# Hymba block on one core: the four q/k/v weight block sums moved from VectorE to accumulating transfers of GpSimd

**Profiler page.** One profiled execution on the slowest core, in us unless ns is written; L12 is line 12 of the kernel. 1 busy time (PEld: TensorE's weight loads), 2 busy tenths in 40 slices (PEclk: granted clock), 3 DMA queues, 4 the chain that ended last, 5 costly groups with the idle time before them and its releaser, 6 DMA issues.

```text
span 1843.8 us, 24805 instructions
## 1 busy us (share of the span) xinstructions
PE 1821.1 (99%) x9322; PEld 1526.7 (83%) x9322; DVE 1275.2 (69%) x1625; ACT 741.3 (40%) x1278; POOL 150.3 (8%) x162
## 2 busy tenths in 40 slices
PE   9999899999999999999999999999999999999998
PEld 7788899888888888888888888888887888888887
DVE  8879777855468877676777767676776756454564
ACT  7776566753345322323234232323223222232342
POOL 1111222210100000000000000000000000000244
PEclk9999999999999999999999999999999999999999
DMA  6886744345576323332335423333235664534755
GB/s 234 294 317 259 261 190 158 105 148 216 193 286 234 126 87 114 117 108 85 101 112 179 149 85 108 118 98 102 85 108 175 261 223 168 189 128 176 247 203 190
DMA packets 134324, 310.78 MB, mean 169 GB/s; under 512 B 6384, under 2 KB 85232, under 8 KB 121072
## 3 DMA queue, kind: packets, MB, share of 16 engines
q1 hardware_dynamic: 134256, 309.90, 48.1%
HBM read 207.64 MB, written 102.24 MB: 168 GB/s over the span
## 4 chain that ended last, share of the span: by engine, by line
PE 75%; DVE 2%; issue 0%; POOL 0%; ACT 0%; DVEq 0%; POOLq 0%
PE T L2016 7%; PE T L2017 7%; PE T L2018 7%; PE ZB L2347 4%; PE ZB L2348 4%; PE ZB L2349 4%; PE T L2348 4%; PE T L2347 4%; PE T L2349 4%; PE S L2348 3%; PE S L2347 3%; PE S L2349 3%; PE ZA L2347 3%; PE ZA L2348 3%; PE ZA L2349 3%; PE ZA L2018 1%
## 5 line engine op out<-in xcount | busy, mean ns | idle before, releaser
L2016 PE MATMUL T<-tb_hi,sb_hi 128*128 128x512 f32 x616 | 239.9, 390 | 1.5 <-DVE sb_lo L1902 1.2
L2018 PE MATMUL T<-tb_hi,sb_lo 128*128 128x512 f32 x616 | 239.7, 389 | 0.0
L2017 PE MATMUL T<-tb_lo,sb_hi 128*128 128x512 f32 x616 | 239.6, 389 | 0.0
L1191 ACT ACTIVATE sb_hi<-sb_raw 128x1408 fp32r<-128x1408 f32 x56 | 77.4, 1381 | 291.0 <-PE T L2018 276.1
L1765 DVE TENSOR_TENSOR t_lo<-t_raw,t_hi 128x1024 fp32r<-128x1024 f32 (+1 forms) x126 | 169.0, 1397 | 0.1
L2347 PE MATMUL ZB<-s_hi,t_hi 128*128 128x512 f32 x352 | 137.1, 389 | 1.1 <-DVE t_lo L1765 1.1
L2016 PEld LDWEIGHTS T<-tb_hi,sb_hi 128*128 128x128 f32 x616 | 115.6, 188 | 26.6 <-issue 2.1
L2347 PE MATMUL T<-s_hi,t_hi 128*128 128x512 f32 x352 | 137.0, 389 | 0.0
L2348 PE MATMUL ZB<-s_lo,t_hi 128*128 128x512 f32 x352 | 137.0, 389 | 0.0
L2349 PE MATMUL T<-s_hi,t_lo 128*128 128x512 f32 x352 | 136.9, 389 | 0.0
L2349 PE MATMUL ZB<-s_hi,t_lo 128*128 128x512 f32 x352 | 136.9, 389 | 0.0
(11 more groups left out here) (310 smaller groups left out, 4278.3 us busy)
## 6 DMA issues: line engine op xcount, KB each, us to landing
t_raw<-w_gu SPq DMA_DIRECT2D x42, 1024.0 KB, 4.7
act_d<-ac SPq DMA_DIRECT2D x22, 1792.0 KB, 8.0
sb_raw<-act_d SPq DMA_DIRECT2D x56, 704.0 KB, 4.0
h_d<-quarters SPq DMA_DIRECT2D x8, 1792.0 KB, 6.6
s_raw<-h_d SPq DMA_DIRECT2D x14, 1024.0 KB, 6.2
lb_hi<-hl_d SPq DMA_DIRECT2D x6, 1792.0 KB, 7.3
lb_lo<-hl_d SPq DMA_DIRECT2D x6, 1792.0 KB, 11.4
tb_raw<-w_dn SPq DMA_DIRECT2D x6, 1536.0 KB, 6.4
```

The source lines that it names most:

```text
L1191: e.activation(sb_hi[it % 2][:, :, :], sb_raw[it % 2][:, :, :], ACT.Copy).then_inc(sb_hi_done, 1)
L2016: e.matmul(out_ap, lhi, rhi, start=start, stop=False)
L2017: e.matmul(out_ap, lhi, rlo, start=False, stop=False)
L2018: return e.matmul(out_ap, llo, rhi, start=False, stop=stop)
```

**Old kernel.**

| | before |
|---|---|
| median of 3 runs | 1845.7 us (1845.24 to 1845.72) |
| the profiled execution | 1845.63 us |
| its span, first to last instruction | 1843.8 us |
| PE busy | 1821.1 us (99%) |
| DVE busy | 1275.2 us (69%) |
| ACT busy | 741.3 us (40%) |
| POOL busy | 150.3 us (8%) |
| mean granted TensorE clock | 0.999 |

**Computes.**

```python
h = rms_norm(x, norm_mix_pre)
z = h @ w_in          # columns: q 512, k 128, v 128, u 512, v' 512
a = window_sink_attention(rope(q), rope(k), v)
s = spatial_gating(gelu(u), gelu(v'))     # per block of 128 positions
x = x + rms_norm(concat(rms_norm(a), rms_norm(s)) @ w_out)
x = x + rms_norm(swiglu(rms_norm(x)))
```

**Patch.** The four subtractions leave VectorE. ScalarE writes the negative of a block, and GpSimd issues transfers that add to what lies in SBUF (`accum_op=ALU.add`):

- At the end of pair 6's list ScalarE negates B12 in place and writes -B11 to `wq_r1`. GpSimd then adds B22 from memory to the first (R3) and B12 from memory to the second (R1). It waits for both, and for lo(0), and adds R3 from SBUF to B11 in its place, which gives R2.
- Behind hi(5) ScalarE writes -R2 to `wq_raw[6]`, and GpSimd adds B21 from memory (R4).
- ScalarE's hi(1) and hi(3) wait for the first two transfers (`wq_added >= 32`), hi(2) for the third (48), hi(6) for the fourth (64). hi(2) moves behind `gelu_v(7, 1)`.
- In GpSimd's list the first three transfers stand ahead of `rstd_v(7, 1)`, with the waits; the fourth stands behind `rstd_v(7, 0)` and ahead of `rms_B(7)`.
- In VectorE's list lo(0) moves behind `uv_u2(7)` and `gate(6, 1)`, and `norm_stats(7, 1)` ahead of `uv_upper(7)`.
- In SyncE's queue `lb_hi` of pair 1 waits for the third negation (`w_made >= 7`, the -R2) and lo(2); `cs` comes behind it, after lo(3), and ahead of the stores of pair 6.

`w_sum` is renamed `w_made`. The core of the diff:

```diff
@@ sync
-            e.wait_ge(w_sum, 4 + 3)
-            e.dma_start(cs[:, :, :], rope).then_inc(cs_in, 16)
-            e.wait_ge(w_sum, 4 + 4)
+            e.wait_ge(w_made, 4 + 3)
             e.wait_ge(w_split, 9 + 3)
             load_hl_hi(1)
+            e.wait_ge(w_split, 9 + 4)
+            e.dma_start(cs[:, :, :], rope).then_inc(cs_in, 16)
             store_mixB(NP - 2)
-            e.wait_ge(w_sum, 4 + 4)
             e.wait_ge(w_split, 9 + 6)
             load_hl_lo(1)
@@ gpsimd
+            def add_wq(dst, src):
+                e.dma_start(dst[:, :, :], src, accum_op=ALU.add).then_inc(wq_added, 16)
+
...
+                if j + 1 == NP:
+                    e.wait_ge(w_made, 4 + 1)
+                    add_wq(wq_in[B12], w_qkv[B22, :, :, :])
+                    e.wait_ge(w_made, 4 + 2)
+                    add_wq(wq_r1, w_qkv[B12, :, :, :])
+                    e.wait_ge(wq_added, 32)
+                    e.wait_ge(w_split, 9 + 1)
+                    add_wq(wq_in[B11], wq_in[B12][:, :, :])
                 rstd_v(j, 1)
                 if j + 1 == NP:
                     rms_B(j - 1)
                 rstd_v(j, 0)
+            e.wait_ge(w_made, 4 + 3)
+            add_wq(wq_raw[6], w_qkv[B21, :, :, :])
             rms_B(NP - 1)
@@ scalar
+                    e.wait_ge(wq_added, {R1: 32, R2: 48, R3: 32, R4: 64}[t])
...
+            def wq_negative(dst, src):
+                e.activation(dst[:, :, :], src[:, :, :], ACT.Copy, scale=-1.0).then_inc(w_made, 1)
...
                 gelu_v(j, 1)
                 if not ahead:
+                    wq_hi_part(2)
                     wq_hi_part(3)
...
                 gelu_v(j, 0)
+                if j == NP - 2:
+                    e.wait_ge(w_in_loaded[B12], 32)
+                    wq_negative(wq_in[B12], wq_in[B12])
+                    e.wait_ge(in_done, 7 * (NP - 1))
+                    e.wait_ge(w_in_loaded[B11], 32)
+                    wq_negative(wq_r1, wq_in[B11])
                 if not ahead:
                     wq_hi_part(5)
+                    e.wait_ge(in_done, 7 * NP)
+                    e.wait_ge(wq_added, 48)
+                    wq_negative(wq_raw[6], wq_in[B11])
                 gelu_u(j, 1)
@@ vector
-                if not ahead:
-                    wq_sum(R1)
-                    wq_lo_part(0)
-                    wq_sum(R2)
                 uv_u2(j)
                 if j > 2:
                     gate(j - 1, 1)
+                if not ahead:
+                    wq_lo_part(0)
                 uv_u3(j)
...
                     wq_lo_part(1)
-                    wq_sum(R3)
                 gate(j - 1, 0)
...
+                    norm_stats(j, 1)
                     uv_upper(j)
-                    norm_stats(j, 1)
                     wq_lo_part(2)
                     normed(j, 1)
                     uv_lower(j)
-                    wq_sum(R4)
                     wq_lo_part(3)
```

More of the change, by code:

```diff
@@ L88, in build_kernel @@
     wq_in = {q: at(f"wq_in{q}", kb, [HK, ZQ]) for q, kb in ((B22, 8), (B21, 0), (B12, 60), (B11, 22))}
-    wq_r1, wq_r2 = at("wq_r1", 16, [HK, ZQ]), at("wq_r2", 22, [HK, ZQ])
+    wq_r1 = at("wq_r1", 16, [HK, ZQ])
     xa_raw = [at(f"xa_raw{i}", w_at[5 + i] + 12, [2, Q]) for i in range(2)]
@@ L205, in build_kernel @@
     xq_scaled, lsum_done, lhi_done, lsplit = sem("xq_scaled"), sem("lsum_done"), sem("lhi_done"), sem("lsplit")
-    w_sum, w_hi_done, w_split = sem("w_sum"), sem("w_hi_done"), sem("w_split")
+    w_made, w_hi_done, w_split = sem("w_made"), sem("w_hi_done"), sem("w_split")
+    wq_added = sem("wq_added")
     hl_out, norm_step = sem("hl_out"), sem("norm_step")
@@ L248, in build_kernel, with wq_src @@
     yf_done, out_done, x1r_in, out_stored = sem("yf_done"), sem("out_done"), pair("x1r_in"), sem("out_stored")
+    def wq_src(t):
+        return {R1: wq_r1, R2: wq_in[B11], R3: wq_in[B12], R4: wq_raw[6]}[t] if t >= R3 else wq_in[t]
     def rows(t):
@@ L760, in uv_copy @@
                 if j == 1:
-                    e.wait_ge(w_sum, 1)
+                    e.wait_ge(w_made, 1)
                 e.activation((bp1, bp5)[c][:, :], GU[j % 2][c], ACT.Copy).then_inc(in_copied, 1)
@@ L789, in gelu_v @@
                     e.wait_ge(w_split, 2)
-                    e.wait_ge(w_sum, 4)
+                    e.wait_ge(w_made, 4)
                     e.activation(dst[:, :], GU[0][1 + par], ACT.Gelu, scale=r).then_inc(gel_done, 1)
@@ L811, in wq_hi_part @@
                 if t < R3:
-                    src = wq_in[t]
-                    e.wait_ge(w_in_loaded[t], 32 if t != B11 else 32)
-                else:
-                    src = {R1: wq_r1, R2: wq_r2}[t] if t in (R1, R2) else wq_raw[i]
-                    e.wait_ge(w_sum, 4 + {R1: 1, R2: 2, R3: 3, R4: 4}[t])
+                    e.wait_ge(w_in_loaded[t], 32)
+                else:
+                    e.wait_ge(wq_added, {R1: 32, R2: 48, R3: 32, R4: 64}[t])
+                src = wq_src(t)
                 e.activation(wq_hi[i][:, :, :], src[:, :, :], ACT.Copy).then_inc(w_hi_done, 1)
+            def wq_negative(dst, src):
+                e.activation(dst[:, :, :], src[:, :, :], ACT.Copy, scale=-1.0).then_inc(w_made, 1)
             e.preload_act_table(ACT.Gelu)
@@ L835, in _ @@
             scale_xq(1)
-            e.wait_ge(w_sum, 1)
+            e.wait_ge(w_made, 1)
             wu_hi_part(1, wu_raw[1])
             left_hi(1, 0)
-            e.wait_ge(w_sum, 2)
+            e.wait_ge(w_made, 2)
             wu_hi_part(2, wu_raw[2])
@@ L843, in _ @@
             stats_x(0)
-            e.wait_ge(w_sum, 3)
+            e.wait_ge(w_made, 3)
             wu_hi_part(6, wu_raw[6])
             uv_copy(1, 0)
-            e.wait_ge(w_sum, 4)
+            e.wait_ge(w_made, 4)
             wu_hi_part(3, wu_raw[3])
@@ L889, in _ @@
                     wq_hi_part(1)
-                    wq_hi_part(2)
                 if ahead:
@@ L1283, in wu_sum @@
                             wu_lo_part(5, wu_b22, 4)
-                    ins.then_inc(w_sum, 1)
+                    ins.then_inc(w_made, 1)
                 if i == 2:
                     e.wait_ge(w_in_loaded[B22], 16)
-                    e.wait_ge(w_sum, 1)
+                    e.wait_ge(w_made, 1)
                     e.tensor_tensor(wu_raw[2][:, :, :], wu_b22[:, :, :], wu_raw[1][:, :, :],
-                                    ALU.subtract).then_inc(w_sum, 1)
+                                    ALU.subtract).then_inc(w_made, 1)
                 if i == 3:
-                    e.tensor_tensor(wu_raw[3][:, :, :], wu_b22[:, :, :], wu_b12[:, :, :], ALU.subtract).then_inc(w_sum, 1)
+                    e.tensor_tensor(wu_raw[3][:, :, :], wu_b22[:, :, :], wu_b12[:, :, :], ALU.subtract).then_inc(w_made, 1)
                 if i == 6:
                     e.wait_ge(w_in_loaded[B21], 16)
-                    e.wait_ge(w_sum, 2)
+                    e.wait_ge(w_made, 2)
                     e.wait_ge(in_done, 3)
                     e.tensor_tensor(wu_raw[6][:, :, :], wu_b21[:, :, :], wu_raw[2][:, :, :],
-                                    ALU.subtract).then_inc(w_sum, 1)
+                                    ALU.subtract).then_inc(w_made, 1)
             def gate(j, par):
@@ L1364, in uv_lower @@
                 e.tensor_tensor(bv21[:, :], GU[j % 2][3], bu2[:, :], ALU.add).then_inc(v21_first, 1)
[L1366 to L1388, removed]
             def wq_lo_part(i):
                 t = UP_PRODUCTS[i][1]
-                src = wq_in[t] if t < R3 else {R1: wq_r1, R2: wq_r2}[t] if t in (R1, R2) else wq_raw[i]
+                src = wq_src(t)
                 e.wait_ge(w_hi_done, 9 + i + 1)
```

**Outcome.** The edit cost 0.79% of the run time.

The changed kernel takes 1860.13 us (median of 4 runs, 1859.54 to 1860.56) against 1845.47 (4 runs, 1845.03 to 1845.72): a ratio of 1.0079, 95% interval 1.0067 to 1.0091, or 14.7 us more. The profiled execution after took 1860.56 us, its span is 1858.8. Forecast was 1856.5 with a range of 1847 to 1866: the sign and the place were right, and one term was taken at half its size.

What follows compares the result with a forecast made beforehand. Product 6 was taken to wait on the last sum, `lb_hi`, store, gate(7, 1), lo(6); shifts of 4.7 (`lb_hi`), 2.5 (`cs`) and 3.7 (fourth transfer) sum to 10.9 us on 1845.63, giving 1856.5, range 1847 to 1866.

Steps and rivals of the forecast that it cites:

- The rotation behind it: From product 6 to the transposes of `turn_qk(0)`: 6.83 us, so a shift of product 6 shifts all that follows.
- The first two transfers: GpSimd's adding transfers for R3 and R1: both landed at 177.7, bounds 174.7 and 186.6.
- cost nothing: Two early negations on ScalarE, 1.49 us each, fit its idle 3.08 us and end near 168.5.
- The third transfer: GpSimd's adding transfer that makes R2: ready at 183.5, bounds 178.5 and 197.5, with 1.0 taken for the issue.
- ScalarE from R2 on: ScalarE's work from hi(2) to the third negation: 10.3 us without a gap, ending at 193.8, so `lb_hi` +4.7 us.
- the value of 1.5: Bytes an adding transfer moves, relative to a plain copy: two reads and one write, 1.18 MB.
- `cs`: Load now between `lb_hi` and the stores in SP's queue: +2.5 us (1.9 to 2.5) for the store gate(7, 1) awaits.
- The fourth transfer: R4's adding transfer beside `lb_hi`, `cs` and the store: +3.7 us; bounds 0 and 3.7, 7.4 at triple bytes.
- The clock: PE at 1.2 GHz after idling ahead of product 6: at most 1.8 us; 0 taken, 1.8 kept for the range.
- The relief counts: Rival: transfers in time, only VectorE's 2.92 us of PE waits go, 1842.7; chance of same 0.23, faster 0.04.
- Heavier transfers: Rival: adding triples the bytes, shift 28.6 us, 1874; chance 0.13 together with held GpSimd issues.
- the held issue: Rival: two GpSimd issues each held for one VectorE operation of 1.75 us, adding 3.5: 1860; within the shared 0.13.

Runs made afterwards that it cites:

- e1: The kernel before, with the load of `cs` moved behind `lb_hi` and ahead of pair 6's stores; 1847.61 us against 1844.95, ratio 1.0014.
- e3: The changed kernel, R4 made by one subtraction of VectorE ahead of lo(3), without the third negation and fourth transfer; 1852.39 us, ratio 1.0039 to the kernel before.
- e4: The changed kernel, pair 6's stores put ahead of `lb_hi` and its wait in SyncE's queue; 1858.90 us, ratio 1.0076 to the kernel before.
- e2: The changed kernel with its four GpSimd transfers as plain copies, additions left out; 1851.86 us, ratio 1.0039 to the kernel before.
- e5: The kernel before, only R4 made by ScalarE's negation and GpSimd's adding transfer, three sums staying on VectorE; 1851.83 us against 1845.48, ratio 1.0032.
- e6: The kernel before without the four VectorE sums, plain blocks in their place and a plain load for R4's; 1842.56 us, ratio 0.9984.

**Why the prediction was right, and where it was off.**

*The bound.* The reading that product 6 hangs on the chain last sum, `lb_hi`, store, gate(7, 1), lo(6) held: e1 lengthened it by `cs` alone, and the rows of after name the store. *The rotation behind it* took 221.96 - 215.12 = 6.84 us against 6.83, so the shift went through undiminished.

*The first two transfers* are the step that failed. Forecast for both landed was 177.7; hi(1) started on the second at 181.70. About 0.7 us of the 4.0 is the start: B11 landed after 167.0, as the second negation's wait of 0.81 shows, and it ended at 169.17 instead of 168.5; "cost nothing" was wrong there, since the second transfer is issued behind it. In e3 and e4, which have the same work up to here, this negation didn't wait. The rest is mostly the weight: with doubled bytes in the same formula the landing goes from 177.7 to 168.5 + (1.03 + 3.15)/0.37 = 179.8. About 1.2 us is left, and the windows of after (columns as above) show it as a tail:

```profile
177.00:178.00 1.00, 1.00 (x11) 0.96 (x10) 0.71 (x2) 0.00 (x0) 0.00 (x0) 1.00 0.97 199
178.00:179.00 1.00, 1.00 (x7) 0.82 (x6) 0.00 (x0) 0.00 (x0) 0.00 (x0) 1.00 0.76 154
179.00:180.00 1.00, 1.00 (x6) 0.83 (x5) 0.00 (x0) 0.00 (x0) 0.00 (x0) 1.00 0.13 25
180.00:181.00 1.00, 1.00 (x6) 0.79 (x6) 0.00 (x0) 0.00 (x0) 0.00 (x0) 1.00 0.06 12
```

The engines are full until 178, and the last few packets trickle on until 181; why is open. It varies with the execution: the second transfer landed 18.8 us behind rms_B(5) here, 18.1 in e3 and 17.4 in e4.

*The third transfer* was issued at 181.90 and landed 6.2 later, so R2 was there at 188.1, not 183.5; from the second landing on (169.48 + 12.1 = 181.6) that is 6.5 us, where 5.8 was forecast. *ScalarE from R2 on* took 198.4 - 188.15 = 10.25 us, 10.3 forecast. So `lb_hi` slipped by 9.3 instead of 4.7. The prediction's formula says how much of that is the weight: with single bytes the third negation ends at 190.6, +1.5, and e2 with plain copies measured 1.7; with doubled bytes it ends at 197.0, +7.9. So 3.2 of the missing 4.6 us is the weight, and the rest is mostly the late start and the tail. My own bounds had it (-0.3 to +18.7); the value of 1.5 between ends far apart was counted from reads and writes, with no row behind it.

*`cs`* was 2.5, measured alone 2.4. *The fourth transfer* was 3.7, measured alone 3.8 (e5). That agreement is partly luck: the term was 1.5 times the bytes at 318 GB/s, and with the doubled bytes this rate would have given 4.9. Together they cost 13.85 - 8.41 = 5.4 instead of 6.2: less than the sum of both. It isn't that part of the fourth came behind the store: it landed at 198.78 + 12.0 = 210.8, ahead of gate(7, 1). Why the two cost less together is open. The Trainium skill, "DMA: Bandwidth & Descriptors", section "Issuing engines are not separate DMA queues", says that transfers of different engines interleave on the same 16; e5 agrees with its 3.8 us, and the reading of a queue with spare engines, which would have made it 0, falls. Sum: 9.3 + 5.4 = 14.7 against 10.9.

*A wait that was not named.* The prediction listed what is queued behind the new waits on GpSimd and ScalarE, and left out VectorE: lo(1) idles 5.42 us for hi(1), and gate(6, 0) behind it makes product 0 start at 186.17 instead of 182.36. That, the 1.14 ahead of product 2 and the 2.50 ahead of product 4 ("none worth naming" was forecast at products 3 and 4) cost nothing of their own: all of them end before the store's path does.

*The clock.* TensorE was granted 0.50 (1.2 GHz) from 209 to 218, after idling since 204.8, and product 6's first matmul took 0.69 us instead of 0.44. The 0 taken for this was right in sum: PE isn't what ends the 6.84 us, since `turn_qk(0)` still waits 0.83 us for GpSimd's `krot`.

*The rivals.* The relief counts: e6 puts its prize at 2.9 us, as forecast (1842.7, measured 1842.56), so the case was sized right and its condition, -R2 by 184, was missed by 14 us. Heavier transfers: neither the triple bytes (1874) nor the held issue (1860). The time lies on the latter's figure, for another reason: the issues took 0.87 to 1.04 us (1.21 at most, in e4), near the 1.0 taken, and 1.03 beside VectorE's work in e5. The Trainium skill, "SBUF — State Buffer", section "Summary: rules for kernel authors", warns of starved descriptor writing under VectorE's faster modes; the rows here, beside subtractions of two float32 operands, show none.

**What to carry to other kernels.**

Before work is taken off a busy engine, price what that engine's waits are worth (here 2.9 us, seen in three brackets) and follow the thing released last: a sum of 1.75 us was replaced by a chain of a negation, an issue and a landing of 6 to 12 us, and that chain set the loads and stores queued behind it. A transfer that adds is no free operation: it loaded the transfer engines about twice as long as a copy of the same bytes, so it wants a quiet stretch and a consumer that isn't near. Where the weight of a new operation has no row, carry the whole range to the end and measure the operation by itself first.

**What the hardware showed that was not expected.**

- A transfer that adds filled the 16 engines (0.98) at 195 GB/s, where the same transfer as a copy filled them (0.94 to 1.03) at 393 to 418; alone, 768 KB within SBUF landed in 6.2 us against 3.9 as a copy, and 3.15 MB took 28.6% against 14.6% of the engines' time from 160 to 215 us.
- GpSimd's issue of it took 0.86 to 1.21 us over all runs, against 0.54 to 0.72 for a copy of the same shape.
